# Four edits in one: a crossed rotary key with packed query rotation columns, scans for the trailing sums, LayerNorm moments on ScalarE, and summed squares for the RMS norms

## Chip, cores, metric

The kernel runs on the 8 cores of one Trainium2 chip. Each core computes 4 of the 32 sequences; nothing is exchanged. The metric is the device time of the slowest core, in microseconds (us). All weights and tokens start in device memory, and the output ends there.

## What is computed

For each token of 1024 features, `h = x @ w_in` is split into six parts, 2368 columns in all:

```
x_q, x_kv, k_rope_raw, gate_a, u_pool, gate_b = split(x @ w_in)
q   = rms_norm(x_q) @ w_uq            # 4 heads of 128 plain + 64 rotated columns
k,v = rms_norm(x_kv) @ w_ukv          # 4 heads of 128 + 128
q_rope, k_rope rotated: [t1*cos - t2*sin, t1*sin + t2*cos], k_rope shared by the heads
o   = softmax(causal(q.k + q_rope.k_rope) * scale) @ v
y_a = o * silu(gate_a)
y_b = (trailing mean of u over 2/4/8/16 tokens - u) @ pool_w * pool_scale * silu(gate_b)
x   = layer_norm(alpha * x + concat(y_a, y_b) @ w_out)
```

The sequences have 2048 tokens. RMS norm needs the mean of squares of each token over 512 (q) or 256 (kv) features; LayerNorm needs mean and variance over 1024.

## The kernel before

**Tiling.** A group is 512 tokens of one sequence; there are 16 groups, `n`, and `tg = n % 4` is the place in the sequence. Between projections the tokens lie along the free dimension. All matmuls are bf16 with 128x128 weights and up to 512 moving columns.

**Stages of a group on TensorE**, in program order: (1) the *middle* (list MIDDLE), in which 13 chunks of the input projection (8 matmuls each, L302) alternate with 16 second projections: S0 to S3 keys and S4 to S7 values (2 matmuls each, L322 and L326), and S8 to S15 queries (4 matmuls each, L332; two for each head, one of plain and one of rotation columns). Each result has a PSUM bank of a ring of 8, and a bank is taken again when the engine that reads it is done (`bank_left`). (2) *Attention*: scores (L429 with the plain part, L431 with the rotated one), exponentials on ScalarE (L541), a triangular mask on GpSimd (L279) for the four diagonal blocks of a head, then weighted values (L390), three steps behind the scores. A group has 4·4·(tg+1) such steps. In the last steps the six early chunks (q and kv) of the next group are computed. (3) 16 transposes of the attention output (L448), the q sums of squares of the next group, `ssq_q` (L360: 4 matmuls with a matrix of ones), (4) the *output projection*, 8 half tiles of 8 matmuls (L466); after the first half tile come the kv sums, `ssq_kv` (L366 and L368: 2 wide matmuls and 8 of one column).

**VectorE** takes, in program order: in the middle the LayerNorm scaling of the group before (`finish`, L638 and L642, of the tiles 0 and 1 first), the rotated key (`roped_key`, L597 to L604), `finish` of tile 2, keys, `finish` of tile 3, keys, the rotation table (L683), then trailing sums (`window`, L619 to L631: log2(w) shifted adds over the tokens) between the query parts (`query`, L655 and L658). With tg = 0 all four windows lie in the middle, otherwise two of them lie in attention. In attention it normalises each head (L704, L706) and multiplies the gates (L717, L723). In the output projection it makes the next angle table (L555 to L568), then the residual (L741), the statistics of it (L744), and mean and variance (L748).

**ScalarE** copies and squares the early chunks (L476, L477), takes the logarithm and exponential for the RMS factors (L481 to L488), the inverse deviation of LayerNorm (L493, L495), the sine table (L506, which loads a function table), then evacuates the chunks of the middle (L516 to L530), loads the exponential's table (L532) and computes exponentials. **GpSimd** masks and issues the loads of the next tokens; **SP** issues the other transfers. The order on each engine is fixed by hand; engines meet by semaphores.

At the start `fold_pool` multiplies pool_w into the u columns of w_in (L293), for which a 2 MB transfer (`w_ut`) must be there.

Of the kernel before, what the change touches and what calls it, by code (L numbers as in the profile page):

```python
# [35 lines left out]
NB = 12  # L36
# [6 lines left out]
             (SECOND, 12), (SECOND, 13), (CHUNK, 17), (CHUNK, 18), (SECOND, 14), (SECOND, 15)])  # L43
# [29 lines left out]
def build_nc():  # L73
# [11 lines left out]
    w_uq = din("w_uq", [128, 4, 1024])  # L85
# [11 lines left out]
    with ExitStack() as es:  # L97
# [9 lines left out]
        w_uq_bf = sb("w_uq_bf", [128, 4, 4, 256], BF16)  # L107
# [30 lines left out]
        pws = sb("pws", [128, 2, L], F32)  # L138

        sqkv = pws[:, 0, :].bitcast(BF16)[:, 0:2 * TG].rearrange("p (c t) -> p c t", c=2)  # L140
# [8 lines left out]
        stats = sb("stats", [128, 4, 12], F32)  # L149
        mv = sb("mv", [128, 4, 4], F32)  # L150
# [5 lines left out]
        stg_uq = Kn_flat[:].bitcast(F32).rearrange("p (k c) -> p k c", k=4)  # L156
# [8 lines left out]
        d_win = [sem(f"d_win{i}") for i in range(5)]  # L165
# [40 lines left out]
        v_stat = sem("v_stat")  # L206
        v_mv = sem("v_mv")
# [3 lines left out]
        g_ones = sem("g_ones")  # L211
        g_mask = sem("g_mask")
# [5 lines left out]
        def sync_program(sp):  # L218
# [8 lines left out]
            sp.wait_ge(d_win[1], 16)  # L227
# [5 lines left out]
            sp.wait_ge(d_win[4], 16)  # L233
            for n in range(NG):
# [6 lines left out]
                if n + 1 < NG:  # L241
                    sp.wait_ge(v_kr, 4 * n + 3)
                    sp.dma_start(out=posi, in_=pos_g[n + 1:n + 2, :].broadcast_to([128, TG])).then_inc(d_pos, 16)
                for tt in range(4):
                    sp.wait_ge(v_fin, 8 * n + 2 * tt + 2)
                    sp.dma_start(out=out_t[n, tt], in_=xres[:, tt, :]).then_inc(d_store[tt], 16)
            for tt in range(4):
                sp.wait_ge(d_store[tt], 16 * NG)

        def pool_program(gp):  # L250
# [3 lines left out]
            gp.dma_start(out=w_in_bf[:, XQ + 1:XKV], in_=w_in[:, XQ + 1:XKV]).then_inc(d_win[1], 16)  # L254
            gp.dma_start(out=mats_bf[:], in_=cst_mats).then_inc(d_mats, 16)
            gp.dma_start(out=w_in_bf[:, XKV:U], in_=w_in[:, XKV:U]).then_inc(d_win[2], 16)
            gp.dma_start(out=w_in_bf[:, GA:GB], in_=w_in[:, GA:GB]).then_inc(d_win[3], 16)
            gp.dma_start(out=w_in_bf[:, GB:NCH], in_=w_in[:, GB:NCH]).then_inc(d_win[4], 16)
            gp.memset(smalls[:], 0.0).then_inc(g_small, 1)
            gp.memset(ubuf[:, :, 0:HALO], 0.0).then_inc(g_small, 1)  # L260
            for n in range(NG):
# [7 lines left out]
                if n == 0:  # L269
                    gp.dma_start(out=w_out_bf[:], in_=w_out).then_inc(d_wout, 16)  # L270
                    gp.wait_ge(p_fold, 8)
                    gp.memset(Vaug[:, :, :, 128:129], 1.0).then_inc(g_ones, 1)

                for h in range(4):
                    for j in range(4):
# [4 lines left out]
                                         channel_multiplier=-1).then_inc(g_mask, 1)  # L280

# [541 lines left out]
```

## Time and profile before

| | us |
|---|---|
| median of 3 runs (lowest, highest) | 1412.44 (1388.06, 1483.1) |
| profiled execution | 1388.05 |
| its span on the slowest core | 1386.9 (all cores 1384.3 to 1386.9) |
| TensorE busy | 1325.2 (96%) |
| VectorE busy | 844.0 (61%) |
| ScalarE busy | 694.1 (50%) |
| GpSimd busy | 98.8 (7%) |

The span runs from the first to the last instruction of a core. Busy time is a mean over stages with different limits: what an engine holds up is seen only in the idle time of TensorE, stage by stage. PE is TensorE's matmul side, PEld its weight loads, DVE is VectorE, ACT is ScalarE, POOL is GpSimd.

### The profile page before, as it was taken

The numbers are of one execution on the slowest core, as the hardware profiler recorded it, in microseconds if no ns is written. First come the engines' busy times: TensorE is split into PE (matmuls) and PEld (weight loads), VectorE is DVE, ScalarE is ACT, GpSimd is POOL, SyncE is SP. The second block draws the span as 40 slices with busy tenths as digits, with TensorE's granted clock in tenths as the row PEclk, the third lists the DMA queues.
The fourth block names the chain that finished last, engine by engine and source line by source line (L and its number), as shares of the span: only waits on it lengthen the run. The fifth ranks groups of instructions, "written<-read, shape, count | busy, mean of one in ns | idle before, by whom it ended". The sixth has DMA issues, their size and how long they took to land.

```text
span 1386.9 us, 26446 instructions; the slowest of 8 cores (1384.3 to 1386.9 us)
## 1 busy us (share of the span) xinstructions
PE 1325.2 (96%) x8069; PEld 693.5 (50%) x8224; DVE 844.0 (61%) x1526; ACT 694.1 (50%) x1377; POOL 98.8 (7%) x302
## 2 busy tenths in 40 slices
PE   4899999999999999999999999999999999999995
PEld 1544545546544454644644455464554445455462
DVE  0458576382496848466277766638438694845826
ACT  1343535638534373744834354473663536364481
POOL 1010100100001010000101010010000101000000
PEclk9999999999999999999999999999999999999998
DMA  9961223130131413023023231411113232120301
GB/s 161 230 142 71 69 62 99 32 114 17 32 129 32 129 32 95 36 45 115 2 62 99 62 100 31 130 32 69 62 31 118 44 108 45 69 70 1 122 2 62
DMA packets 27927, 102.75 MB, mean 74 GB/s; under 512 B 3472, under 2 KB 3600, under 8 KB 27024
## 3 DMA queue, kind: packets, MB, share of 16 engines
q1 hardware_dynamic: 22176, 78.17, 17.4%
q0 software_dynamic: 5616, 22.87, 10.1%
q8 instruction: 73, 1.20, 0.4%
q14 instruction: 62, 0.51, 0.1%
HBM read 90.35 MB, written 33.55 MB: 89 GB/s over the span
## 4 chain that ended last, share of the span: by engine, by line
PE 82%; DVE 9%; issue 4%; DMA 3%; ACT 2%; POOL 1%; DVEq 0%; ACTq 0%; POOLq 0%; SPq 0%
PE pb L302 32%; PE pb L466 12%; PE pb L390 9%; PE pb L431 8%; PE pb L429 7%; PE pb L332 6%; PE pb L322 2%; PE pb L326 2%; DVE xres L741 1%; DMA w_in_bf<-w_in 1%; DVE xres L638 1%; DMA Vaug<-w_ut 1%; DVE pws L619 1%; PE pb L448 1%; ACT pT L541 1%
## 5 line engine op out<-in xcount | busy, mean ns | idle before, releaser
L302 PE MATMUL pb<-xT,w_in_bf 128*128 128x512 bf16 x2373 | 553.0, 381 | 25.9 <-DMA xT<-x_tr 16.0
L302 PEld LDWEIGHTS pb<-xT,w_in_bf 128*128 128x128 bf16 x2432 | 234.7, 98 | 298.8 <-issue 32.3
L541 ACT ACTIVATE pT<-pb 128x512 bf16<-128x512 f32 (+3 forms) x640 | 319.0, 534 | 49.7 <-PE pb L431 31.6
L390 PE MATMUL pb<-Vaug,pT 128*128 128x129 bf16 x2176 | 228.1, 220 | 10.2 <-POOL pT L279 7.9
L390 PEld LDWEIGHTS pb<-Vaug,pT 128*128 128x128 bf16 x2176 | 168.5, 98 | 128.2 <-issue 18.4
L466 PE MATMUL pb<-w_out_bf,yT 128*128 128x512 bf16 x995 | 224.3, 379 | 2.0 <-DVE yT L723 0.5
L431 PE MATMUL pb<-qr,kdup 128*128 128x512 bf16 (+3 forms) x639 | 220.7, 347 | 2.6
L704 DVE RECIPROCAL rs<-pb 128x2 f32<-128x2 f32 x128 | 21.8, 170 | 314.2 <-PE pb L390 311.3
L429 PE MATMUL pb<-qn,Kn 128*128 128x512 bf16 (+3 forms) x591 | 203.3, 344 | 0.0
L279 POOL TENSOR_SCALAR_AFFINE_SELECT pT<-pT 128x128 bf16<-128x128 bf16 x256 | 76.9, 313 | 1207.1 <-ACT pT L541 1203.5
L466 PEld LDWEIGHTS pb<-w_out_bf,yT 128*128 128x128 bf16 x1024 | 98.9, 98 | 117.6 <-issue 0.5
L332 PE MATMUL pb<-xq_bf,w_uq_bf 128*128 128x512 bf16 x502 | 120.4, 379 | 0.5
L522 ACT ACTIVATE sgb<-pb 128x512 bf16<-128x512 f32 x64 | 38.2, 597 | 154.1 <-PE pb L302 154.1
L493 ACT ACTIVATE mv<-mv 128x1 f32<-128x1 f32 x64 | 13.0, 203 | 183.6 <-DVE mv L748 183.6
L744 DVE BATCH_NORM_STATS2 stats<-xres 128x6 f32<-128x512 f32 x128 | 88.8, 694 | 13.5 <-DVE xres L741 0.5
L642 DVE SCALAR_TENSOR_TENSOR xres<-xres,mv,lnb_bc 128x1024 f32<-128x1024 f32 x64 | 82.2, 1285 | 12.0 <-DVE xres L638 12.0
L741 DVE SCALAR_TENSOR_TENSOR xres<-xres,pb 128x512 f32<-128x512 f32 x128 | 86.8, 678 | 2.5 <-PE pb L466 1.6
L526 ACT ACTIVATE sga<-pb 128x512 bf16<-128x512 f32 x64 | 38.2, 597 | 91.9 <-PE pb L302 91.9
L638 DVE SCALAR_TENSOR_TENSOR xres<-xres,mv,lng_bc 128x1024 f32<-128x1024 f32 x64 | 81.0, 1266 | 0.5
L332 PEld LDWEIGHTS pb<-xq_bf,w_uq_bf 128*128 128x128 bf16 x512 | 50.1, 98 | 60.4
L619 DVE TENSOR_TENSOR pws<-pws 128x512 f32<-128x512 f32 (+1 forms) x96 | 67.4, 702 | 10.0
L476 ACT ACTIVATE xq_bf<-pb 128x512 bf16<-128x512 f32 x64 | 38.2, 597 | 65.1 <-PE pb L302 62.7
(77 smaller groups left out, 1061.3 us busy)
## 6 DMA issues: line engine op xcount, KB each, us to landing
xres<-x SPq DMA_DIRECT2D x64, 512.0 KB, 8.7
out<-xres SPq DMA_DIRECT2D x64, 512.0 KB, 2.7
xT<-x_tr POOLq DMA_DIRECT2D x32, 512.0 KB, 8.7
scrX<-positions SPq DMA_DIRECT2D x16, 256.0 KB, 9.6
w_in_bf<-w_in POOLq DMA_DIRECT2D x2, 1024.0 KB, 43.4
w_out_bf<-w_out POOLq DMA_DIRECT2D x1, 2048.0 KB, 75.1
Vaug<-w_ut SPq DMA_DIRECT2D x1, 2048.0 KB, 17.7
Kn<-w_uq SPq DMA_DIRECT2D x1, 2048.0 KB, 37.2
```

What stands on the lines that cost most here:

```text
L302: m = pe.matmul(banks[bank][:], lhsT=w_in_bf[:, ORDER[i], kc, :], rhs=xT[:, n % 2, kc, :], start=(kc == 0), stop=(kc == 7))
L332: m = pe.matmul(banks[bank][:], lhsT=w_uq_bf[:, kc, (b - 8) // 2, (b % 2) * 128:(b % 2) * 128 + 128], rhs=xq_bf[:, kc, :], start=(kc == 0) ...
L390: m = pe.matmul(banks[pb][:, g0:g0 + 129], lhsT=pT[:, step % 4, ql * 128:(ql + 1) * 128], rhs=Vaug[:, kb, h, :], start=(kb == 0 and ql % 2 ...
L429: pe.matmul(banks[bank][:, c0:TG], lhsT=Kn[:, h, kb * 128:(kb + 1) * 128], rhs=qn[:, h, c0:TG], start=True, stop=False)
L431: m = pe.matmul(banks[bank][:, c0:TG], lhsT=kdup[:, kb * 128:(kb + 1) * 128], rhs=qr[:, h, c0:TG], start=False, stop=True)
L466: m = pe.matmul(banks[RING[k]][:], lhsT=yT[:, c, tt * 128:(tt + 1) * 128], rhs=w_out_bf[:, c, half * 512:(half + 1) * 512], start=(c == 0) ...
L541: act.activation(out=pT[:, step % 4, c0:TG], in_=banks[s % 4][:, c0:TG], func=AF.Exp, scale=SCALE).then_inc(a_exp, 1)
L619: ve.tensor_tensor(out=dst[:, lo:L], in0=src[:, lo:L], in1=src[:, lo - sh:L - sh], op=ALU.add).then_inc(v_win, 1)
L638: ve.scalar_tensor_tensor(out=xt, in0=xt, scalar=mv[:, tt, 0:1], in1=lng_bc[:], op0=ALU.subtract, op1=ALU.mult).then_inc(v_fin, 1)
L642: ve.scalar_tensor_tensor(out=xt, in0=xt, scalar=mv[:, tt, 2:3], in1=lnb_bc[:], op0=ALU.mult, op1=ALU.add).then_inc(v_fin, 1)
L741: ve.scalar_tensor_tensor(out=xh, in0=xh, scalar=ALPHA, in1=banks[RING[k]][:], op0=ALU.mult, op1=ALU.add).then_inc(v_res, 1)
L744: ve.bn_stats(out=stats[:, tt, half * 6:(half + 1) * 6], in_=xh).then_inc(v_stat, 1)
```

## The change

- **Queries.** w_uq is laid out with 6 column blocks instead of 8: the rotation columns of all four heads, without the swapped copy, fill two blocks. `rope_queries` makes from one such bank two heads, each with two products (bank rows x table rows 0 to 63, bank rows x table rows 64 to 127), four VectorE instructions a bank. The key takes over the crossing: its lower half is [difference, sum], its upper half [sum, -difference]. NS = 14 second projections instead of 16.
- **Order of the middle.** The last two gate chunks stand before the last two query projections; the start of attention waits for query 1's evacuation and step 3 for query 3's.
- **Squares.** `add_squares` on GpSimd adds q's four squares in three additions and kv's two in one; ssq_q is then one matmul, ssq_kv one wide and four narrow ones, and it moves behind the second half tile.
- **Trailing sums.** For windows of 4, 8 and 16 one scan (add the token, subtract the one that leaves) with a carried last value; for 2 one subtraction. The halo is copied once a group.
- **Moments.** The residual instruction also gives its sums; the mean, the sum of squared differences, logarithm and exponential run on ScalarE. bn_stats and bn_aggr go. `normalise` of tiles 0 and half of tile 1 moves into the output projection.
- **Gates.** Two gate products follow the window of 4, two follow at the old place.
- **Start and end.** Three w_in transfers become six; the last output tile is normalised and stored in halves.

```diff
-        w_uq_bf = sb("w_uq_bf", [128, 4, 4, 256], BF16)
+        w_uq_bf = sb("w_uq_bf", [128, 4, 6, 128], BF16)
...
-             (SECOND, 12), (SECOND, 13), (CHUNK, 17), (CHUNK, 18), (SECOND, 14), (SECOND, 15)])
+             (CHUNK, 17), (CHUNK, 18), (SECOND, 12), (SECOND, 13)])
...
+            def add_squares(n):
+                for c in range(2):
+                    gp.wait_ge(a_chunk, NA * n + 2 * c + 2)
+                    gp.tensor_tensor(out=sq_bf[:, 2 * c, :], in0=sq_bf[:, 2 * c, :], in1=sq_bf[:, 2 * c + 1, :], op=ALU.add).then_inc(g_sq, 1)
+                gp.wait_ge(g_sq, 4 * n + 2)
+                gp.tensor_tensor(out=sq_bf[:, 0, :], in0=sq_bf[:, 0, :], in1=sq_bf[:, 2, :], op=ALU.add).then_inc(g_sq, 1)
+                gp.wait_ge(a_chunk, NA * n + 6)
+                gp.tensor_tensor(out=sqkv[:, 0, :], in0=sqkv[:, 0, :], in1=sqkv[:, 1, :], op=ALU.add).then_inc(g_sq, 1)
...
             def ssq_q(n):
-                for c in range(4):
-                    pe.wait_ge(a_chunk, NA * n + c + 1)
-                    m = pe.matmul(banks[Q_BANK][:], lhsT=ones, rhs=sq_bf[:, c, :], start=(c == 0), stop=(c == 3))
-                m.then_inc(p_ssq, 1)
+                pe.wait_ge(g_sq, 4 * n + 3)
+                pe.matmul(banks[Q_BANK][:], lhsT=ones, rhs=sq_bf[:, 0, :], start=True, stop=True).then_inc(p_ssq, 1)
...
             def moments(n):
                 for tt in range(4):
-                    act.wait_ge(v_mv, 4 * n + tt + 1)
-                    act.activation(out=mv[:, tt, 2:3], in_=mv[:, tt, 1:2], func=AF.Ln, bias=LN_EPS, scale=1.0).then_inc(a_ln, 1)
+                    act.wait_ge(v_res, 8 * n + 2 * tt + 2)
+                    act.activation(out=spare[:, 0:2], in_=sums[:, tt, :], func=AF.Copy, scale=-1.0 / 1024,
+                                   accum_out=mv[:, tt, 0:1]).then_inc(a_ln, 1)
+                    act.wait_ge(a_ln, 16 * n + 4 * tt + 1)
+                    act.activation(out=spare[:], in_=xres[:, tt, :], func=AF.Square, bias=mv[:, tt, 0:1], scale=1.0,
+                                   accum_out=mv[:, tt, 1:2]).then_inc(a_ln, 1)
...
-                    ve.tensor_tensor(out=dst[:, lo:L], in0=src[:, lo:L], in1=src[:, lo - sh:L - sh],
-                                     op=ALU.add).then_inc(v_win, 1)
...
+                ve.tensor_tensor_scan(out=run, data0=token, data1=left, initial=0.0 if first else wlast[:, g:g + 1],
+                                      op0=ALU.add, op1=ALU.subtract).then_inc(v_win, 1)
...
+            def rope_queries(n, pair):
+                bank = banks[bank_of(SECOND, 9 + pair)]
+                ve.wait_ge(p_second, NS * n + 9 + pair + 1)
+                for a in range(2):
+                    rows = bank[64 * a:64 * a + 64, :]
+                    ve.tensor_tensor(out=qr[0:64, 2 * pair + a, :], in0=rows, in1=tabT[0:64, :], op=ALU.mult).then_inc(v_second, 1)
+                    ve.tensor_tensor(out=qr[64:128, 2 * pair + a, :], in0=rows, in1=tabT[64:128, :],
+                                     op=ALU.mult).then_inc(v_second, 1)
...
                         ve.scalar_tensor_tensor(out=xh, in0=xh, scalar=ALPHA, in1=banks[RING[k]][:], op0=ALU.mult,
-                                                op1=ALU.add).then_inc(v_res, 1)
-                        ve.wait_ge(v_res, 8 * n + k + 1)
-                        ve.bn_stats(out=stats[:, tt, half * 6:(half + 1) * 6], in_=xh).then_inc(v_stat, 1)
...
+                                                op1=ALU.add, accum_out=sums[:, tt, half:half + 1]).then_inc(v_res, 1)
+                    if tt == 1:
+                        normalise(n, 0, 0)
+                    if tt == 2:
+                        normalise(n, 0, 1)
+                        normalise(n, 1, 0)
```

## Rows read from the trace of the kernel before

**Rows 1.** The page: busy time and share by engine, the chain's shares.
```profile
PE 1325.2 (96%) x8069; PEld 693.5 (50%) x8224; DVE 844.0 (61%) x1526; ACT 694.1 (50%) x1377; POOL 98.8 (7%) x302
PE 82%; DVE 9%; issue 4%; DMA 3%; ACT 2%; POOL 1%; DVEq 0%; ACTq 0%; POOLq 0%; SPq 0%
```
**Rows 2.** Windows of group 4: middle, output projection; PE, PEld, DVE, ACT, POOL busy.
```profile
383.20:416.00 32.80, 32.64 (x151) 14.87 (x153) 29.92 (x46) 12.64 (x21) 0.00 (x0) 1.00 0.41 137
438.00:452.40 14.40, 14.29 (x73) 6.66 (x74) 12.64 (x24) 3.72 (x12) 0.00 (x0) 1.00 0.00 1
```
**Rows 3.** Timeline, PE, two query projections and the next chunk: start, length, instruction.
```profile
405.63 1.89 PE L332 MATMUL pb<-xq_bf,w_uq_bf 128*128 128x512 bf16 x8
407.36 1.89 PE L302 MATMUL pb<-xT,w_in_bf 128*128 128x512 bf16 x8
```
**Rows 4.** Timeline, end of attention in group 5.
```profile
510.62 0.59 ACT L477 ACTIVATE sq_bf<-pb 128x512 bf16<-128x512 f32 x1
513.88 1.41 DVE L723 TENSOR_TENSOR yT<-pb,sga 128x512 bf16<-128x512 bf16 x4 [2.91 <-PE pb L448]
514.27 1.03 PE L360 MATMUL pb<-sq_bf,mats_bf 128*128 128x512 bf16 x4
515.14 1.89 PE L466 MATMUL pb<-w_out_bf,yT 128*128 128x512 bf16 x7
516.86 0.38 PE L366 MATMUL pb<-pws,mats_bf 128*128 128x512 bf16 x1
517.50 1.24 PE L466 MATMUL pb<-w_out_bf,yT 128*128 128x512 bf16 x5
```
**Rows 5.** Timeline, the last group.
```profile
1356.87 1.42 DVE L723 TENSOR_TENSOR yT<-pb,sga 128x512 bf16<-128x512 bf16 x4 [0.17 <-DVE on L706]
1357.99 13.76 PE L466 MATMUL pb<-w_out_bf,yT 128*128 128x512 bf16 x62 [0.54 <-DVE yT L723]
1382.69 1.28 DVE L642 SCALAR_TENSOR_TENSOR xres<-xres,mv,lnb_bc 128x1024 f32<-128x1024 f32 x1 [0.17 <-DVE xres L638]
```
**Rows 6.** Timeline, GpSimd's masks, alone and beside shifted adds.
```profile
417.47 1.19 POOL L279 TENSOR_SCALAR_AFFINE_SELECT pT<-pT 128x128 bf16<-128x128 bf16 x4 [56.56 <-ACT pT L541]
493.56 1.51 POOL L279 TENSOR_SCALAR_AFFINE_SELECT pT<-pT 128x128 bf16<-128x128 bf16 x3 [0.15 <-ACT pT L541]
```
**Rows 7.** Timeline, group 4: middle and start of attention.
```profile
383.19 8.80 PE L302 MATMUL pb<-xT,w_in_bf 128*128 128x512 bf16 x40
383.49 0.67 DVE L741 SCALAR_TENSOR_TENSOR xres<-xres,pb 128x512 f32<-128x512 f32 x1
387.25 0.72 ACT L506 ACTIVATE tabT<-tabu,cols 128x512 f32<-128x512 f32 x1
390.52 0.68 DVE L597 TENSOR_TENSOR scrX<-pb,tabT 128x512 f32<-128x512 f32 x1
400.65 0.68 DVE L683 TENSOR_TENSOR tabT<-tabT,rinvq 128x512 f32<-128x512 f32 x1
415.99 0.38 PE L429 MATMUL pb<-qn,Kn 128*128 128x512 bf16 x1
417.67 0.68 DVE L658 TENSOR_TENSOR qr<-pb,tabT 128x512 bf16<-128x512 f32 x1
418.60 0.39 PE L390 MATMUL pb<-Vaug,pT 128*128 128x129 bf16 x4 [1.36 <-POOL pT L279]
```
**Rows 8.** Groups of instructions by line and shape: busy, mean ns, idle before.
```profile
L642 DVE SCALAR_TENSOR_TENSOR xres<-xres,mv,lnb_bc 128x1024 f32<-128x1024 f32 x64 | 82.2, 1285 | 12.0 <-DVE xres L638 12.0
L619 DVE TENSOR_TENSOR pws<-ubuf 128x512 f32<-128x512 f32 x16 | 11.1, 691 | 3.7 <-DVE on L706 3.7
```
**Rows 9.** The same view, ScalarE, the narrowest and the widest exponential.
```profile
L541 ACT ACTIVATE pT<-pb 128x512 bf16<-128x512 f32 x448 | 255.8, 597 | 48.7 <-PE pb L431 31.1 <-PE pb L390 1.9
L541 ACT ACTIVATE pT<-pb 128x128 bf16<-128x128 f32 x64 | 18.0, 281 | 0.0
```
**Rows 10.** The chain in order of time: the transfer ahead of the fold.
```profile
23.19 17.71 DMA Vaug<-w_ut
```

More of the change, by code:

```diff
@@ L164, in build_nc @@
         d_mats = sem("d_mats")
-        d_win = [sem(f"d_win{i}") for i in range(5)]
+        d_win = [sem(f"d_win{i}") for i in range(8)]
         d_wout = sem("d_wout")
@@ L614, in window @@
-                for st in range(g + 1):
-                    if st > 0:
-                        ve.wait_ge(v_win, n_win)
-                    dst = pws[:, st % 2, :]
-                    lo += sh
-                    ve.tensor_tensor(out=dst[:, lo:L], in0=src[:, lo:L], in1=src[:, lo - sh:L - sh],
-                                     op=ALU.add).then_inc(v_win, 1)
+                w, first = POOL_W[g], n % NTG == 0
+                token = ubuf[:, g, HALO:L]
+                left = ubuf[:, g, HALO - w:L - w]
@@ new lines, in window @@
+                if w == 2:
+                    ve.tensor_tensor(out=yT[:, 4 + g, :], in0=ubuf[:, g, HALO - 1:L - 1], in1=token,
+                                     op=ALU.subtract).then_inc(v_win if first else v_pooled, 1)
+                    if first:
+                        n_win += 1
+                        ve.wait_ge(v_win, n_win)
+                        ve.memset(yT[:, 4 + g, 0:1], 0.0).then_inc(v_pooled, 1)
+                    return n_win
+                run = pws[:, g % 2, :]
+                ve.tensor_tensor_scan(out=run, data0=token, data1=left, initial=0.0 if first else wlast[:, g:g + 1],
+                                      op0=ALU.add, op1=ALU.subtract).then_inc(v_win, 1)
@@ L621, in window @@
+                n_win += 1
+                ve.wait_ge(v_win, n_win)
+                if n % NTG < NTG - 1:
+                    ve.tensor_copy(out=wlast[:, g:g + 1], in_=run[:, TG - 1:TG]).then_inc(v_win, 1)
                     n_win += 1
-                    src, sh = dst, sh * 2
-                if n % NTG == 0:
+                if first:
+                    ve.tensor_tensor(out=run[:, 0:HALO], in0=run[:, 0:HALO], in1=poolc[:, g, :], op=ALU.mult).then_inc(v_win, 1)
+                    n_win += 1
@@ new lines, in window, with normalise @@
+                return n_win
+            def normalise(n, tt, step):
+                xt = xres[:, tt, :]
+                if step == 0:
+                    ve.wait_ge(a_ln, 16 * n + 4 * tt + 2)
+                    if n == 0 and tt == 0:
+                        ve.wait_ge(d_ln, 32)
+                    ve.scalar_tensor_tensor(out=xt, in0=xt, scalar=mv[:, tt, 0:1], in1=lng_bc[:], op0=ALU.add,
+                                            op1=ALU.mult).then_inc(v_fin, 1)
+                else:
+                    ve.wait_ge(v_fin, 8 * n + 2 * tt + 1)
+                    ve.wait_ge(a_ln, 16 * n + 4 * tt + 4)
+                    ve.scalar_tensor_tensor(out=xt, in0=xt, scalar=mv[:, tt, 1:2], in1=lnb_bc[:], op0=ALU.mult,
+                                            op1=ALU.add).then_inc(v_fin, 1)
@@ L709, in vector_program @@
                         ve.wait_ge(v_on, k)
[L710 to L718 removed]
+                    if tg > 0 and h == 0:
+                        n_win = window(n, 0, 2, n_win)
+                    if tg > 0 and h == 1:
+                        n_win = window(n, 1, 3, n_win)
+                        pool_gate(n, 3, 1)
+                        pool_gate(n, 2, 2)
+                    if h == (2 if tg > 0 else 3):
+                        pool_gate(n, 0, 3)
+                        pool_gate(n, 1, 4)
                 for tt in range(4):
```

205 lines of the change are left out of this document (108 added, 97 removed).

## The prediction

> **What bounds the kernel.** I read the busy times and the chain of waits first. TensorE is busy 96% of the span and holds 82% of the chain [rows 1]; the other engines matter only where TensorE waits for them. The windows by stage then show that this holds inside the stages: in the middle of group 4 TensorE works 32.64 of 32.80 us, in the output projection 14.29 of 14.40 [rows 2]. VectorE is nearly as full in that middle, 29.92 us, and in the projection 12.64. So a matmul taken out of these stages shortens the kernel by its own pace as long as VectorE, ScalarE and GpSimd keep up, and VectorE's margin in the middle is what I have to work out.
>
> **Fewer query matmuls.** Eight matmuls of 512 columns go in each of 16 groups. Their pace is the distance between starts, not the 379 ns of a record: eight of them take 407.36 − 405.63 = 1.73 us [rows 3]. 16 x 1.73 = **27.7 us**, all on the path.
>
> **ssq_q.** Four matmuls take 514.27 to 514.92 by that pace plus one, so 15 groups could gain 3 x 0.216 each (the first group's lie ahead of the wait for the fold, where a gain is lost). But the output projection also waits for the second gate product after the transposes. In the last group, where no ssq_q stands between, it starts 1357.99 − 1356.87 = 1.12 us after VectorE begins these products [rows 5]. In group 5 they begin at 513.88 [rows 4], so it can start at 515.00, against 515.14 now. 15 x 0.14 = **2.1 us**.
>
> **ssq_kv.** The sums take 517.50 − 516.86 = 0.64 us [rows 4] and are halved: 15 x 0.32 = **4.8 us**. Behind the second half tile its banks are still free in time, since the logarithm of kv is wanted only before half tile 6, some 7 us later.
>
> **GpSimd's additions.** The last square of q ends at 510.62 + 0.59 = 511.21 [rows 4]. Behind it now stand two dependent additions before ssq_q may run. The trace has no GpSimd addition. Bounds for one: from below one mask, 1.19/4 = 0.30 us [rows 6], from above two reads of four times its elements, 2 x 4 x 0.30 = 2.4. I take 4 x 0.30 = 1.2, the count of elements. With an estimated 0.7 us for three handovers the chain is 3.1 us. It may be 515.00 − 0.22 − 511.21 = 3.6 us long before the output projection slips. Booked at nothing; what hides it is two early chunks, the transposes and the wait for the gate product. A mask beside VectorE's shifted adds takes 1.51/3 = 0.50 us, not 0.30 [rows 6]; in the 4 groups with tg = 0 gate products stand beside the second addition's start, which could cost some tenths each. The next tokens' load, queued behind the additions, leaves some 9 us later and is wanted a group later, 69 us or more; nothing.
>
> **VectorE in the middle.** Times are from the start of the middle, 383.19 [rows 7]. The last residual ended at 384.16, the sine began at 387.25 and ended at 387.97, or +4.8. ScalarE's new chain per tile is a copy, a square over 1024, a logarithm, an exponential. The square, from 281 ns at 128 and 597 at 512 columns [rows 9], is 0.597 + 512 x 0.00082 = 1.02 us. Against VectorE's statistics (0.69 + 0.21 us before) that makes the sine end at about +5.3. VectorE now has only one scaling pass (1.28 [rows 8]) ahead of the rotated key, so it waits for the sine: key at +5.3, where it began at 390.52 = +7.3. From the key's start to the table's product took 400.65 − 390.52 = 10.1 us [rows 7]; the key's extra pass (0.68) and the small negation add 1.0. The table's product ends at 5.3 + 11.1 + 0.7 = +17.1. Then the window of 16: the scan is not in the trace; from below it costs one shifted add, 0.69 [rows 8], from above I set two passes, 1.38, and take this, because two operations are chained in it. With the small copies and the combining pass 2.6 us: +20.0. Query 0 waits for its matmuls (+20.1) and ends at +20.7. Four half-height products for two heads at 0.68 and some 0.05 of handover, 2.9 us: +24.0. Window of 8, 2.6: +26.6. Second pair, +29.5; query 1, +30.1. Attention now begins at 415.99 − 383.19 − 1.73 = +31.07 [rows 7]. **Margin 1.0 us.** Queries 2 and 3 end about 0.9 us after that start, and step 3 wants them 1.3 us after it (1.0 with tg = 0, where its scores are early anyway). Booked at nothing, with a thin cover.
>
> **Start of attention with tg = 0.** The first weighted values wait for all query parts. In group 4 the last one ended at 417.67 + 0.68 = 418.35 and the matmul started at 418.60; the view names GpSimd, whose first mask had been done since about 417.8 [rows 7]. Now query 3 ends near 416.9 in that time scale, and ScalarE and the mask decide: some 0.4 us in each of four groups. **1.7 us.** The window of 4 and two gates then end about 4 us after the start, where head 0's sums come due; nothing.
>
> **Output projection.** Statistics leave VectorE (8 x 0.69), three scaling passes (3 x 1.28 [rows 8]) come in: it is less loaded than before. ScalarE has room there: 3.72 us busy of 14.4 [rows 2], plus four chains of some 2 us.
>
> **Start.** The w_in parts arrive singly, so TensorE begins earlier, but the fold still waits for w_ut, which is issued behind the same bytes, at 23.19, and takes 17.7 us [rows 10]. Nothing; bounds −2 to +3 us.
>
> **End.** Before, the last pass began at 1382.69 and ended at 1383.97, 26.0 us after the projection's start [rows 5]. Now: last half tile ready at 13.9; VectorE, delayed by the scalings of tiles 0 and 1, ends the residuals at 16.2; tile 2's two passes end at 18.9; ScalarE's chain for tile 3 is done by then; four half passes end at 21.9. **4.1 us.**
>
> Sum: 27.7 + 2.1 + 4.8 + 1.7 + 4.1 = 40.4 us, against the profiled execution's 1388.05 (span 1386.9). That gives **1348 us**. The profiled execution equals the lowest of the three runs shown, 24 us under their median of 1412; my number is for an execution like the profiled one.
>
> **Rivals.**
> - *GpSimd's chain is late* (1382 us). At the upper bound, 2.4 us an addition, the chain is 5.5 us, 1.9 over its room: 15 x 1.9 = 28, plus the 2 and more that contention costs with tg = 0, up to 34. For it: the room is short and a mask beside VectorE took two thirds longer. Against: that bound pays each element twice. Chance 0.12.
> - *VectorE is late at the start of attention* (1368 us). If accumulated sums, half-height products or scans take 2.3 us more than I put, 1.3 is left after the margin: 15 x 1.3 = 20 us given back. For it: 29.92 of 32.80 us busy [rows 2]. Against: half a dozen prices would have to be off together. Chance 0.12.
> - *The residual with its sum runs at half pace* (slower). Its place is the output projection: 8 passes of 1.28 instead of 0.67 us [rows 7, 8] put 4.9 us on VectorE. The room there is small, as it starts behind the angle table, so the last residual, the sine and everything behind come 3.5 to 5 us later. Less the margin of 1.0 that costs 2.5 to 4 us in 15 groups, 38 to 60 us. It cancels the gain at 40.4/15 + 1.0 = 3.7 us of lateness, and gives 1408 at the long end. For it: this form is nowhere in the trace. Against: a plain pass with two fp32 operands in SBUF runs 1024 elements in 1.285 us. Chance 0.06. The Trainium skill, in "Vector Engine (DVE) Microarchitecture Reference", section "Points that are easy to get wrong", says that such an instruction with two non-bf16 SBUF sources halves its throughput because no port is left for the accumulator. By that rule the scaling passes would be slow already; the trace disagrees for them (1.285 us for 1024), and the residual's second source is PSUM.
> - *The start gains too* (1344 us and below), within the forecast's own range.
>
> **Chances.** The forecast, 1338 to 1361, has 0.70. What a measurement of this kernel tells from no change is about 2%: 28 us, so faster ends at 1360. Faster 0.71, within 2% 0.22 (both same-side rivals, and the rival of the residual where it only cancels), slower 0.07. The range 1338 to 1372 holds the forecast and the late VectorE; the other two lie above it.
>
> **What would show it.** Right: 4 records of L332's kind fewer for each of two banks a group, the middle 31.1 us from first chunk to first score, no idle time ahead of the scores. GpSimd's chain wrong: idle TensorE ahead of the one ssq_q matmul, released by GpSimd's addition. VectorE wrong: idle TensorE ahead of a group's first or fourth score, released by a query product. Residual wrong: L741's successor near 1.2 us instead of 0.68. The forecast falls if these idle times sum to over 12 us.

## The result and the profile after

The changed kernel takes **1346.36 us**, the median of ten executions, beside 1400.87 for the kernel before on the same chip. The ratio is **0.9695, 95% interval 0.9683 to 0.9707**. (In some executions of either kernel one die shows a lower granted clock and a longer time; the ratio leaves them out, and without them the kernel before takes about 1388 us.) The profiled execution took 1345.16 us. First the page of the changed kernel: span, busy time by engine, and the chain's shares.

```profile
span 1344.1 us, 26219 instructions; the slowest of 8 cores (1343.1 to 1344.1 us)
...
PE 1293.2 (96%) x7968; PEld 673.4 (50%) x7968; DVE 775.0 (58%) x1432; ACT 790.4 (59%) x1633; POOL 177.2 (13%) x369
...
PE 93%; DMA 3%; issue 1%; ACT 1%; DVE 1%; POOL 1%; ACTq 0%; DVEq 0%; POOLq 0%; SPq 0%
```

Beside [rows 1], VectorE lost 69 us of work, ScalarE gained 96 and GpSimd 78. TensorE's share of the busy time is the same 96%, but it holds 93% of the chain instead of 82%, and VectorE 1% instead of 9%: VectorE hardly stands in the path now. The windows of group 4, middle and output projection, show where TensorE's time went (length, then PE, PEld, DVE, ACT, POOL busy):

```profile
374.67:405.75 31.08, 31.08 (x145) 14.11 (x144) 25.70 (x41) 14.06 (x25) 0.00 (x0) 1.00 0.47 139
427.43:441.56 14.13, 14.13 (x70) 6.46 (x71) 11.80 (x25) 8.13 (x24) 2.28 (x3) 1.00 0.53 87
```

TensorE is busy for all of both; [rows 2] had 32.80 and 14.40. VectorE's busy time fell from 29.92 to 25.70 in the middle. To place the whole gain, I took from both timelines the first matmul of each stage and summed the distances, in us:

| stage | before | after | difference | forecast |
|---|---|---|---|---|
| start, to the first score | 84.1 | 82.9 | −1.2 | −1.7 |
| middle, 15 groups | 493.3 | 466.2 | −27.1 | −26.0 |
| attention, 16 | 535.5 | 536.0 | +0.5 | −1.7 |
| transposes to projection, 16 | 28.4 | 22.9 | −5.5 | −2.1 |
| projections but the last, 15 | 216.7 | 211.9 | −4.8 | −4.8 |
| last projection to the end | 28.9 | 24.2 | −4.7 | −4.1 |
| span | 1386.9 | 1344.1 | −42.8 | −40.4 |

### The profile page after: what moved, and what is told of

Same layout as the page of the kernel before. It is cut to its first block, busy times and chain, and to the rows that moved or that the text cites. A ratio compares the mean times of both kernels' runs of the same rounds, so it can differ in the third digit from the quotient of the medians.

```text
span 1344.1 us, 26219 instructions; the slowest of 8 cores (1343.1 to 1344.1 us)
## 1 busy us (share of the span) xinstructions
PE 1293.2 (96%) x7968; PEld 673.4 (50%) x7968; DVE 775.0 (58%) x1432; ACT 790.4 (59%) x1633; POOL 177.2 (13%) x369
## 3 DMA queue, kind: packets, MB, share of 16 engines
q8 instruction: 71, 1.16, 0.4%
## 4 chain that ended last, share of the span: by engine, by line
PE 93%; DMA 3%; issue 1%; ACT 1%; DVE 1%; POOL 1%; ACTq 0%; DVEq 0%; POOLq 0%; SPq 0%
PE pb L326 38%; PE pb L487 17%; PE pb L411 9%; PE pb L450 8%; PE pb L452 8%; PE pb L356 6%; PE pb L350 2%; PE pb L346 2%; DMA w_in_bf<-w_in 1%; DMA Vaug<-w_ut 1%; ACT pT L569 1%; PE pb L469 1%; PE pb L317 1%; POOL pT L301 1%; PE pb L387 0%
## 5 line engine op out<-in xcount | busy, mean ns | idle before, releaser
L450 PE MATMUL pb<-qn,Kn 128*128 128x512 bf16 (+3 forms) x640 | 222.1, 347 | 0.0
L809 DVE SCALAR_TENSOR_TENSOR xres<-xres,pb 128x512 f32<-128x512 f32 x128 | 84.1, 682 | 30.6 <-PE pb L487 30.5
L356 PE MATMUL pb<-xq_bf,w_uq_bf 128*128 128x512 bf16 x384 | 90.7, 379 | 0.0
L687 DVE SCALAR_TENSOR_TENSOR xres<-xres,mv,lnb_bc 128x1024 f32<-128x1024 f32 x63 | 80.8, 1283 | 5.6 <-DVE xres L682 5.6
L682 DVE SCALAR_TENSOR_TENSOR xres<-xres,mv,lng_bc 128x1024 f32<-128x1024 f32 x63 | 80.6, 1280 | 0.7 <-ACT spare L517 0.2
L517 ACT ACTIVATE spare<-xres,mv 128x1024 bf16<-128x1024 f32 x64 | 73.5, 1148 | 5.9
L450 PEld LDWEIGHTS pb<-qn,Kn 128*128 128x128 bf16 x640 | 62.6, 98 | 14.4 <-issue 1.4
L452 PEld LDWEIGHTS pb<-qr,kdup 128*128 128x128 bf16 x640 | 62.6, 98 | 8.5
L558 ACT ACTIVATE ubuf<-pb 128x512 f32<-128x512 f32 x64 | 36.3, 591 | 47.5 <-PE pb L326 47.5
```

The costliest lines, as they stand in the source:

```text
L356: m = pe.matmul(banks[bank][:], lhsT=w_uq_bf[:, kc, b - 8, :], rhs=xq_bf[:, kc, :], start=(kc == 0), stop=(kc == 3))
L450: pe.matmul(banks[bank][:, c0:TG], lhsT=Kn[:, h, kb * 128:(kb + 1) * 128], rhs=qn[:, h, c0:TG], start=True, stop=False)
L452: m = pe.matmul(banks[bank][:, c0:TG], lhsT=kdup[:, kb * 128:(kb + 1) * 128], rhs=qr[:, h, c0:TG], start=False, stop=True)
L517: act.activation(out=spare[:], in_=xres[:, tt, :], func=AF.Square, bias=mv[:, tt, 0:1], scale=1.0, accum_out=mv[:, tt, 1:2]).then_inc(a_ln, 1)
L682: ve.scalar_tensor_tensor(out=xt, in0=xt, scalar=mv[:, tt, 0:1], in1=lng_bc[:], op0=ALU.add, op1=ALU.mult).then_inc(v_fin, 1)
L687: ve.scalar_tensor_tensor(out=xt, in0=xt, scalar=mv[:, tt, 1:2], in1=lnb_bc[:], op0=ALU.mult, op1=ALU.add).then_inc(v_fin, 1)
```

## The experiments

Unless another kernel is named, each is the changed kernel with one edit. "Theory" is throughout: **TensorE sets the pace, and the rest of the change is what lets the other engines keep up with a shorter middle stage.** The rival: the shorter matmul list gives its gain by itself. A middle stage is counted from its first matmul to the group's first score.

### 1. The shorter matmul list alone

The kernel before, with only the packed rotation columns, the crossed key and the middle stage's new order; statistics, shifted adds, squares and end as before.

```diff
                 query(n, 0)
+                rope_queries(n, 0)
                 n_win, n_halo = window(n, 2, 1, n_win, n_halo)
+                rope_queries(n, 1)
                 query(n, 1)
```

> The kernel before with one part of the change: packed rotation columns, crossed key, four half-height products a bank, and the new order of the middle. Scans, moments, squares, gates, start and end stay as before. Theory (TensorE sets the pace only while VectorE keeps up): VectorE's path to query 1 is, from the rows of before, +18.1 +1.0 (key) for the table's product, 4.3 window of 16, 0.6, 2.9 first pair, 3.4 window of 8, 2.9 second pair, 0.6: +34.1 us, against +31.1 for TensorE. Each middle then lasts about 34 us instead of 32.85, so this part alone makes the kernel slower: 1400 to 1412 us. Rival (a matmul less is worth its pace anyway): middle 31.1 us, 1360 us.

Measured: 1413.87 us, ratio 1.0179 (1.0162 to 1.0196), **slower than before** by 1.8%, with 27.7 us of matmuls gone. TensorE's waits for VectorE (waiting for whom: us, times, longest):

```profile
PE pb L432 <- DVE qn L664: 35.9, 19, 2.7
PE pb L305 <- DVE Kn L658: 12.4, 15, 1.0
```

L432 is the score, L305 a chunk of the projection. The theory holds, though the time is 2 us past the range expected. Without VectorE's relief the middle is 33.9 to 34.8 us instead of 32.8 to 33.0, 19.6 us more in 15 groups: the extra passes of the crossed key and the half-height products overrun what was left. The attention stages grew by 8.3 us too, nearly all of it in the four groups with tg = 0 and in group 5. The second row I had not expected; it comes back below.

### 2. Shifted adds instead of scans

```diff
-                ve.tensor_tensor_scan(out=run, data0=token, data1=left, ...)
+                for st in range(g + 1):
+                    ve.tensor_tensor(out=dst[:, lo:L], in0=src[:, lo:L],
+                                     in1=src[:, lo - sh:L - sh], op=ALU.add)
```

> The changed kernel with its scans replaced by the shifted adds of before (window of 2, halo copy and gates stay as changed). Theory: the windows of 16 and 8 get 1.6 and 0.8 us longer in the middle; query 1 ended 1.24 us before the first score in the changed kernel (404.51 against 405.75), so 1.2 us of each middle comes on TensorE's path: middle 32.2 us, 1346 + 16 x 1.2 = 1364 us. Rival (VectorE's work in the middle is covered, scans save nothing on the path): 1346 us.

Measured: 1364.58 us, ratio 0.9828 (0.9811 to 0.9844), as expected: the scans are worth 18 us. The middles sum to 482.7 us instead of 466.2, which is VectorE's time ahead of query 1; another 1.6 lie in the attention stages. TensorE's wait for it:

```profile
PE pb L450 <- DVE qn L709: 17.5, 19, 1.3
```

### 3. The squares summed on TensorE

GpSimd's additions go, and the ones matmuls read four and two operands again.

```diff
-                pe.wait_ge(g_sq, 4 * n + 3)
-                pe.matmul(banks[Q_BANK][:], lhsT=ones, rhs=sq_bf[:, 0, :], start=True, stop=True)
+                for kc in range(4):
+                    m = pe.matmul(banks[Q_BANK][:], lhsT=ones, rhs=sq_bf[:, kc, :], ...)
```

> The changed kernel without GpSimd's additions: four matmuls for q's squares, two wide and eight narrow for kv's after the first half tile, as before. By the stages of the changed kernel (transposes to output projection 1.39 instead of 1.75 us, projection 14.13 instead of 14.45) it should be 15 x (0.36 + 0.32) = 10 us slower: 1356.5. By the prediction's own term for ssq_q (0.14 a group, the gate product decides) it would be 7 us: 1353. If GpSimd's additions cost VectorE something elsewhere, less than either.

Measured: 1356.25 us, ratio 0.9769 (0.9749 to 0.9788). The additions are worth 9.9 us, and not the 6.9 of the prediction's terms (2.1 and 4.8): the transposes' stages sum to 28.2 us instead of 22.9, the projections' to 240.9 instead of 236.1. So the forecast's 2.1 for ssq_q was the term that was too small.

### 4. The statistics back on VectorE

```diff
+                finish(n - 1, 0)
+                finish(n - 1, 1)
-                normalise(n - 1, 1, 1)
                 roped_key(n)
```
and the statistics stand in the residual loop, as before, with the old end.

> The changed kernel with LayerNorm's statistics on VectorE as before, both scaling passes of tiles 0 and 1 ahead of the rotated key, and the end as before. Theory: the rotated key starts at +7.3 instead of +5.6 in the middle, 1.75 later, of which 1.24 is margin: 0.5 us x 15 = 8 us, plus the end's 4.7: 1359 us. Rival (the moments matter only at the end): 1351 us.

Measured: 1387.68 us, ratio 0.9993 (0.9984 to 1.0003): the whole gain is gone, and it took 29 us more than I expected. The wait is not at the score, where my margin was, but at a chunk of the projection, twice in each of 15 groups:

```profile
PE pb L323 <- DVE Kn L681: 31.5, 30, 1.4
```

L681 is the key's scaling. The middle stage goes round eight banks, so chunks 13 and 14, in places 14 and 17 of the list MIDDLE, need the banks that keys 0 and 2, in places 6 and 9, leave. (The expectation of experiment 5 calls them the eleventh and twelfth bank; by the list they are these.) I had worked with **one** deadline of VectorE, the first score. There is an earlier one. The timeline of the changed kernel has it in view:

```profile
374.67 8.80 PE L326 MATMUL pb<-xT,w_in_bf 128*128 128x512 bf16 x40
...
379.42 0.72 ACT L533 ACTIVATE tabT<-tabu,cols 128x512 f32<-128x512 f32 x1
380.24 0.69 DVE L625 TENSOR_TENSOR scrX<-pb,tabT 128x512 f32<-128x512 f32 x1 [3.25 <-ACT tabT L533]
...
386.35 1.28 DVE L699 TENSOR_TENSOR Kn<-pb,rinvkv 128x512 bf16<-128x512 f32 x2
...
389.35 1.89 PE L326 MATMUL pb<-xT,w_in_bf 128*128 128x512 bf16 x8
...
390.20 1.28 DVE L699 TENSOR_TENSOR Kn<-pb,rinvkv 128x512 bf16<-128x512 f32 x2
...
391.94 1.24 PE L326 MATMUL pb<-xT,w_in_bf 128*128 128x512 bf16 x5
...
403.82 0.69 DVE L705 TENSOR_TENSOR qn<-pb,rinvq 128x512 bf16<-128x512 f32 x1
...
405.75 0.38 PE L450 MATMUL pb<-qn,Kn 128*128 128x512 bf16 x1
```

L699 twice is keys 0 and 1, then 2 and 3. Key 2 is done at 390.20 + 0.68 = 390.88, and the chunk that needs its bank starts at 391.94: 1.06 us, or some 0.9 with the handover. Query 1 is done at 404.5, 1.24 us ahead of the first score; the handover takes 0.25 of that, the distance in every group of experiment 2, where the score waits for query 1, so 1.0 is left. With the statistics on VectorE the last residual of group 5 ends 2.4 us after the middle's start (1.1 in the changed kernel), two full normalisations stand ahead of the rotated key, and the keys come 3.2 us later than in the changed kernel. In group 5 TensorE waits 0.9 us for key 0's bank and then 1.1 for key 2's; over 15 groups that is the row's 31.5.

### 5 and 6. Three passes of no use, ahead of the keys and behind them

```diff
+                for k in range(3):
+                    ve.tensor_tensor(out=on[:, k, :], in0=tabT[:], in1=tabT[:], op=ALU.mult)
                 ve.wait_ge(a_rms, 6 * n + 6)
                 key(n, 0)
```
and, in the other kernel, the same two lines behind `key(n, 3)`.

> The changed kernel with three passes of no use (128x512, f32 in, bf16 out, about 0.6 us each when queued behind one another) on VectorE right ahead of key 0 in every group. Theory: VectorE has two deadlines in the middle stage. The eleventh and twelfth bank of the middle order come free with keys 0 and 2, of which key 2 has about 0.9 us to spare, and the first score needs query 1, which has 1.24. Passes ahead of the keys meet the first: 1.8 less 0.9 is 0.9 a group, times 15 is 13.5, so 1359 to 1361, and the wait shows at a chunk of the projection, on key 2. Rival (one deadline, the first score): 0.6 a group, 1355, and the wait shows at the score. Second rival (any pass counts): 27 more, 1373.

> The changed kernel with the same three passes right behind key 3, ahead of the table product. Only query 1's deadline is met: 1.8 less 1.24 is 0.56 a group, times 15 is 8.4, so 1354 to 1356, the wait at the first score, on query 1 (Theory and first rival agree here; the difference to the passes ahead of the keys, 5 us, is what tells them apart). Second rival: 1373.

Measured: 1361.26 us (ratio 0.9809, 0.9791 to 0.9826) ahead of the keys, 1347.80 (0.9715, 0.9699 to 0.9730) behind them. The same 1.8 us of VectorE work cost 15 us in one place and 1.4 in the other. TensorE's waits, first with the passes ahead, then with the passes behind:

```profile
PE pb L326 <- DVE Kn L699: 11.8, 15, 1.1
PE pb L450 <- DVE qn L705: 1.1, 3, 0.4
```
```profile
PE pb L450 <- DVE qn L705: 3.8, 7, 0.9
```

Ahead of the keys the middle became 31.98 us in 12 of 15 groups, 0.90 longer, the figure expected (32.05 to 32.61 in the other three): the keys' deadline is real and has 0.9 us. Behind the keys I missed: 8.4 expected, 1.4 found. Of the 1.8 us only 1.4 reach query 1 in group 4 (its start moves from 29.15 to 30.57 us behind the middle's) and 1.2 in group 5 (28.92 to 30.11); the rest went where VectorE had been idle, waiting for query 0 and the rotation columns. And the 1.24 us to spare was group 4's, one with tg = 0: less the handover of 0.25 it is 0.99, so 1.42 costs 0.43, and its middle is 31.51 us. Group 5 has 1.47, or 1.22 less the handover, and pays nothing for its 1.19. A margin read at the last link must have the idle time of the links before it added.

### 7. One more addition in GpSimd's chain

```diff
+                gp.wait_ge(g_sq, 5 * n + 3)
+                gp.tensor_tensor(out=sq_bf[:, 0, :], in0=sq_bf[:, 0, :], in1=sq_bf[:, 2, :], op=ALU.add)
```

> The changed kernel with one more addition in GpSimd's chain for q's squares (the third operand is added twice, so q's norm is another). In the changed kernel the last addition ends 0.42 us ahead of the ones matmul that reads it, and the projection behind it waits another 0.24 us for the gate product. One more is 1.15 + 0.14 us. Theory (the chain is serial and has 0.4 to 0.7 to spare): 0.6 to 0.9 us a group, times 15, so 1355 to 1359. Rival (the chain is hidden anyway): 1346. Rival (it had no room): 1365.

Measured: 1356.84 us, ratio 0.9781 (0.9766 to 0.9797), 10.5 more than the changed kernel. Each of the 15 transposes' stages ahead of another group is 2.09 to 2.28 us instead of 1.39 to 1.51, and the timeline shows the chain and who waits:

```profile
427.00 1.15 POOL L276 TENSOR_TENSOR sq_bf<-sq_bf 128x512 bf16<-128x512 bf16 x1 [2.58 <-ACT sq_bf L500]
...
428.29 1.15 POOL L278 TENSOR_TENSOR sq_bf<-sq_bf 128x512 bf16<-128x512 bf16 x1
...
429.59 1.16 POOL L280 TENSOR_TENSOR sq_bf<-sq_bf 128x512 bf16<-128x512 bf16 x1
...
430.89 0.38 PE L385 MATMUL pb<-sq_bf,mats_bf 128*128 128x512 bf16 x1 [0.81 <-POOL sq_bf L280]
```

An addition comes every 1.29 us. Of its 1.29 us some 0.7 reach TensorE, so the change runs with about half a microsecond to spare here; the rival in which this chain was late was near.

### 8. The fold's weights loaded alone

GpSimd issues the gates' weights, the next tokens and the output weights only once w_ut has landed, its first additions of squares ahead of that wait.

```diff
+            add_squares(0)
+            gp.wait_ge(d_fold, 48)
+            gp.dma_start(out=w_in_bf[:, GA:GB], in_=w_in[:, GA:GB]).then_inc(d_win[6], 16)
+            gp.dma_start(out=w_in_bf[:, GB:NCH], in_=w_in[:, GB:NCH]).then_inc(d_win[7], 16)
```

> The changed kernel in which GpSimd issues the loads of the gates' weights, the next tokens and the output weights only once the fold's weights have landed. In the changed kernel those 2 MB take 17.9 us beside the others, and TensorE idles 4.8 us ahead of the fold. Theory (the transfer shares the queues' bandwidth): it lands 4 to 6 us earlier, the fold begins at 38 instead of 42.5, and the time is 1341 to 1343. Rival (the transfer is limited by itself or by the loads that SP has issued behind it): 1346. Rival on the other side: the gates' weights come late for the middle stage, which waits for them, 1348 or more.

Measured: **1338.37 us**, ratio 0.9647 (0.9632 to 0.9662), 8 us below the changed kernel and 3 below the theory. The fold in the timeline of the changed kernel:

```profile
42.52 10.05 PE L317 MATMUL pb<-qn,Vaug 128*128 128x128 f32 x64 [4.77 <-DVE qn L602]
```

The window over it (the granted clock is the number behind GpSimd's), and then the chain's row of the transfer that it waits for (start, length):

```profile
42.50:52.60 10.10, 10.05 (x64) 9.88 (x64) 4.84 (x7) 0.00 (x0) 0.00 (x0) 0.72 1.01 230
```
```profile
23.41 17.87 DMA Vaug<-w_ut
```

The same three in this kernel, whose slowest core is another (3 instead of 7): timeline, window, and the transfer in the list of issues (count, size, us to landing):

```profile
37.81 7.31 PE L318 MATMUL pb<-qn,Vaug 128*128 128x128 f32 x64
```
```profile
37.80:45.20 7.40, 7.32 (x65) 7.12 (x63) 4.84 (x7) 0.96 (x2) 0.88 (x2) 1.00 1.02 270
```
```profile
Vaug<-w_ut SPq DMA_DIRECT2D x1, 2048.0 KB, 11.6
```

Two gains. The transfer lands 6 us sooner and the fold begins 4.7 us earlier. And the same 64 matmuls (in f32, the only ones of the kernel that are not bf16) take 7.3 us instead of 10.05: the granted clock over them is 1.00 instead of 0.72, so part of the fold in the changed kernel ran at the lower of the clock's two levels (1.2 GHz), behind 4.8 us in which TensorE did nothing. On all eight cores the fold takes 8.75 to 10.05 us in the changed kernel, behind idle times of 3.1 to 6.8, and 7.31 to 7.38 here, behind 0 to 1.2.

That the idle time just ahead of the fold lowered the clock is not shown, and other cores speak against it as the sole cause. These are the windows over the fold on core 0 of the kernel before, behind 3.38 us of idle TensorE, and on core 6 of experiment 12, behind 0.31:

```profile
42.55:49.94 7.39, 7.38 (x64) 7.19 (x64) 4.84 (x7) 0.00 (x0) 0.00 (x0) 1.00 1.05 225
```
```profile
36.72:44.87 8.15, 8.15 (x64) 7.96 (x64) 4.84 (x7) 1.37 (x2) 1.98 (x4) 0.90 1.02 276
```

The first is fast behind a long wait, the second slower behind almost none. So of the 8 us the earlier landing is shown; how safely the faster fold comes with it stays open.

### 9. The statistics on VectorE, keys first

The kernel of experiment 4, with the normalisations of tiles 2 and 3 moved behind key 3.

```diff
-                finish(n - 1, 2)
...
                 key(n, 2)
                 key(n, 3)
+                finish(n - 1, 2)
+                finish(n - 1, 3)
```

> The kernel with the statistics on VectorE once more, with the normalisations of tiles 2 and 3 moved behind key 3, so that the keys no longer wait for them; VectorE does the same passes in a group. Theory (the keys' banks were the deadline that made it 1388): the waits for keys go, and what is left is query 1, which ends 32.2 us after the middle stage's start at VectorE's pace, so that the first score comes at 32.3 instead of 31.08: 1.2 a group, times 15 is 18, and the old end's 4.4, on 1346: 1367 to 1372. Rival (VectorE's total work sets the group, wherever it stands): 1385 to 1388.

Measured: 1376.52 us, ratio 0.9910 (0.9879 to 0.9941). Neither number was hit. The waits for keys are gone, and this one is left:

```profile
PE pb L447 <- DVE qn L687: 24.1, 18, 2.2
```

Moving the same passes gave back 11 us, so the keys' banks did cost, and the rival (the place doesn't matter) is out. But they were not all of the difference: seven groups run the middle in 32.34 to 32.46 us, as expected, the others in 32.55 to 33.43. In five of these eight the rotated key begins 9.05 to 9.31 us behind the middle's start instead of 8.78, and in the three with tg = 0 VectorE takes 0.45 us more between the table's product and query 1; what delays the rotated key I did not settle.

### 10 to 12. The short groups' last window and gates

In groups with tg = 0 the window of 4 and two gates stand ahead of head 0's division. On top of experiment 8 I moved them behind head 0's, and then behind head 2's.

```diff
-                    n_win = window(n, 1, 3, n_win)
-                    pool_gate(n, 3, 1)
-                    pool_gate(n, 2, 2)
...
-                    if tg > 0 and h == 1:
+                    if h == (1 if tg > 0 else 0):
```
(in the second, `else 2`.)

> The kernel with the fold's weights loaded alone (1338.4) in which the last pooling window and two gate products of a short group stand behind head 0's division instead of ahead of it, as they did before the change's order in the longer groups. Theory (VectorE's passes beside the first masks slow these: 1.92 us for four against 1.19): the first weighted values come 0.1 to 0.4 us earlier in four groups, 0.4 to 1.6 in all, 1337 to 1338. Rival (the masks' pace is hidden behind the scores): 1338.4. Rival on the other side: the passes now stand beside head 1's division, which head 3's weighted values wait for, 1339 or more.

> The kernel with the window and the two gate products of a short group behind head 2's division, where VectorE was idle for 3.5 us (behind head 0's, they held up head 2's division, and a chunk of the next group waited 2.6 us for its bank, four times 2 to 3.3 us). Theory: that wait is gone and the first masks keep their pace, so the first weighted values come 0.4 us earlier than with the passes ahead of head 0: 1336.8, and a short group's attention stage 19.8 to 20.0 us. Rival (the passes end beside GpSimd's additions of the squares, which slow them, and the first gate product of the transposed stage comes late): 1338 to 1341.

> The kernel with the fold's weights loaded alone and the short groups' window behind head 2, a second time, for more undisturbed runs. By the attention stages' sum (534.3 us against 536.0) it is 1.7 us ahead of the kernel with the loads alone, so 1336.7; if the difference of the stages is given back elsewhere, 1338.4.

Behind head 0: 1348.37 us, ratio 0.9704 (0.9664 to 0.9743), 10 us **slower** than experiment 8. The rival on the other side held, through another buffer than I named: the passes delay the divisions of heads 1 and 2, and the next group's first early chunk, which takes its bank from head 2's division, waits for it, as TensorE's waits show.

```profile
PE pb L327 <- DVE on L769: 10.0, 4, 2.6
```

Behind head 2, where VectorE had been idle for 3.5 us: 1336.38 us at best and 1339.85 in the profiled execution, without a ratio on record, and the second time **1336.43 us**, ratio **0.9631 (0.9616 to 0.9645)**. The four short groups' attention took 19.94, 19.77, 19.76 and 19.76 us, against 20.39, 20.17, 20.18 and 20.17 in experiment 8. This is the fastest version.

## Why the prediction was right, and where it was not

1348 was forecast, 1346.4 measured; the sum was 40.4 us, the span lost 42.8. The mechanism held: TensorE's work was the path, and the other engines kept up. That the total is so close is in part luck, since two terms missed in opposite directions: ssq_q gave 3.4 us more than booked, attention 2.2 less. By its own steps:

**Query matmuls.** 27.7 forecast, 28.3 measured. The 15 later groups lost 1.81 us each in the middle, the 1.73 of the matmuls and short waits that had stood there; TensorE is now busy in all of it. The first group lost 1.2 up to its first score, since its fold began 0.4 us later than before (42.52 against 42.14) and took 10.05 us instead of 9.95.

**VectorE in the middle.** Booked at nothing, and nothing it was. The rotated key came 5.57 us after the middle's start (forecast 5.3), the table product at 16.73 (ended 17.4; forecast 17.1), query 1 ended at 29.8 (forecast 30.1, so 1.24 instead of 1.0 to spare). The forecast's 30.1 has two additions in it that come out too high: 17.1 + 2.6 is 19.7, not 20.0, which the wait for query 0's matmuls covers, and 20.7 + 2.9 is 23.6, not 24.0. Without the second the forecast would have been 29.7 and 1.4, a little on the other side of the measured values. The groups by line and shape of the changed kernel give the prices that the trace of before did not have (busy, mean ns, idle before):

```profile
L660 DVE TENSOR_TENSOR_SCAN pws<-ubuf,wlast 128x512 f32<-128x512 f32 x36 | 46.2, 1284 | 8.2 <-DVE tabT L745 4.1 <-DVE on L772 3.7
...
L660 DVE TENSOR_TENSOR_SCAN pws<-ubuf 128x512 f32<-128x512 f32 x12 | 14.7, 1221 | 1.2 <-DVE tabT L745 1.1
...
L714 DVE TENSOR_TENSOR qr<-pb,tabT 64x512 bf16<-64x512 f32 x64 | 44.0, 688 | 4.6 <-PE pb L356 3.1
...
L809 DVE SCALAR_TENSOR_TENSOR xres<-xres,pb 128x512 f32<-128x512 f32 x128 | 84.1, 682 | 30.6 <-PE pb L487 30.5
L809 DVE DVE_READ_ACCUMULATOR xres<-xres,pb 128x1 f32 x128 | 10.5, 82 | 0.0
...
L517 ACT ACTIVATE spare<-xres,mv 128x1024 bf16<-128x1024 f32 x64 | 73.5, 1148 | 5.9
...
L276 POOL TENSOR_TENSOR sq_bf<-sq_bf 128x512 bf16<-128x512 bf16 x32 | 37.2, 1161 | 79.6 <-ACT sq_bf L498 79.6
```

The scan is near my upper bound of 1.38, at 1.22 to 1.28 us, where a plain pass takes 0.68. The Trainium skill ("DVE: opcode table, instruction layouts, handler registers and perf-mode slots", section "Datapath and trigger behaviour") says that the built-in scan runs at half throughput; the trace agrees. Half the partitions cost a full pass, as assumed. What the step overlooked is the keys' banks: it checked one deadline where there are two, and the one it missed was the tighter (1.06 us against 1.24 in group 4, 0.9 against 1.0 with the handovers). The result does not show that; experiments 4, 5 and 9 do. That the change met it was luck of this step.

**ssq_q.** 2.1 forecast, 5.3 to 5.5 measured. This is the mis-sized term. The step took the wait for the gate products from the last group, 1.12 us from their start, and applied it to all. The timeline of the changed kernel in group 5:

```profile
501.06 1.06 PE L469 MATMUL pb<-mats_bf,on 128*128 128x128 bf16 x16
501.55 1.42 DVE L790 TENSOR_TENSOR yT<-pb,sga 128x512 bf16<-128x512 bf16 x4 [2.91 <-PE pb L469]
...
501.95 0.38 PE L383 MATMUL pb<-sq_bf,mats_bf 128*128 128x512 bf16 x1
...
502.45 3.61 PE L487 MATMUL pb<-w_out_bf,yT 128*128 128x512 bf16 x16
```

The projection begins 0.90 us after the products do, where it was 1.26 before [rows 4], and the products begin at the same distance behind the transposes as before. So its start is 1.39 us behind the transposes' instead of 1.76, and 15 x 0.36 = 5.4. The 1.12 itself was a value of the core that was read: in the last group of the kernel before two of the eight cores have 1.12, the profiled one among them, and six have 0.90, as on core 1:

```profile
1354.56 1.42 DVE L723 TENSOR_TENSOR yT<-pb,sga 128x512 bf16<-128x512 bf16 x4 [0.17 <-DVE on L706]
...
1355.46 4.91 PE L466 MATMUL pb<-w_out_bf,yT 128*128 128x512 bf16 x22 [0.32 <-DVE yT L723]
```

With 0.90 the step's own sum would have been 515.14 - 514.78 = 0.36 us a group, the measured one. The changed kernel has the same two values in its last group, 1.12 on two cores and 0.90 on six; why they differ is open.

**ssq_kv.** 4.8 forecast, 4.8 measured (14.45 to 14.13 us in each projection).

**GpSimd's additions.** An addition takes 1.15 to 1.16 us (taken 1.2, bounds 0.3 and 2.4) and nothing waits for it except once, at the very start. Experiment 7 shows how little was left. The next tokens' load behind them cost nothing.

**Attention with tg = 0.** 1.7 us forecast; these four groups gave 0.2, and the four behind them lost 0.8. The handover that the step named was right, and a contention covered it. In the timeline of the changed kernel the first four masks of group 4 stand beside VectorE's scan and combining pass:

```profile
407.23 1.92 POOL L301 TENSOR_SCALAR_AFFINE_SELECT pT<-pT 128x128 bf16<-128x128 bf16 x4 [44.38 <-ACT pT L569]
...
408.28 0.39 PE L411 MATMUL pb<-Vaug,pT 128*128 128x129 bf16 x4 [1.15 <-POOL pT L301]
```

Four masks take 1.92 us instead of 1.19 [rows 6], so the first weighted values come 2.53 us after the first score, against 2.61 before [rows 7]. With the passes elsewhere they come after 2.13, as in experiment 12, where the first score of group 4 is at 399.28:

```profile
400.76 1.19 POOL L302 TENSOR_SCALAR_AFFINE_SELECT pT<-pT 128x128 bf16<-128x128 bf16 x4 [44.38 <-ACT pT L570]
...
401.41 0.39 PE L412 MATMUL pb<-Vaug,pT 128*128 128x129 bf16 x4 [0.75 <-POOL pT L302]
```

In experiments 11 and 12 the attention stages of the four groups lose 1.7 us by that, the forecast amount; in experiment 10 the masks are as fast, and the late divisions cost more.

**Start and end.** The start was booked at nothing and lost 0.4 us in the fold. The end gave 4.7 instead of 4.1: from the last projection's start, 1319.88, to the end it is 24.2 us (28.9 before).

**The rivals.** VectorE late at the scores did not happen; it is what experiments 1, 2 and 9 show when one of the reliefs is missing. GpSimd late did not happen. The residual at half pace, which would have cancelled the gain, did not happen: 682 ns with the sum, against 678 without it in the kernel before, and a separate read of the accumulator of 82 ns that lies beside the next pass. Two residuals back to back start 0.60 us apart (374.50 and 375.10). The rule of the Trainium skill that I had set against it ("Vector Engine (DVE) Microarchitecture Reference", section "Points that are easy to get wrong") speaks of two sources in SBUF; here one is in PSUM, so the residual's row does not test it. The scaling passes, with two such sources and no sum, take 1280 and 1283 ns for 1024 elements, the residual's pace for each element and not half of it; for these the trace disagrees with the rule.

## What to carry to other kernels

Where matmuls are taken out of a stage that is full, the engine that was nearly full beside it must be relieved by as much: here the same cut took 27 us out of the middle stages with that relief, and made the kernel 25 slower without it. Look for every deadline of that engine, above all the buffer that a matmul far behind is going to need, and give each its margin with the idle time of the links ahead of it added; the place of a pass can count more than its length (15 us against 1.4). At the start, hold back the loads that the next stage does not wait for: that was worth 8 us here.

## What the runs showed of the hardware

- GpSimd and VectorE slow each other. Four 128x128 masks took 1.92 us beside VectorE's scan and 1.19 alone. In the other direction two bf16 gate products took 2.50 us beside GpSimd's additions and 0.84 elsewhere, while the additions stayed at 1.15 to 1.16 (timeline of the changed kernel, group 4):

```profile
408.92 0.84 DVE L722 TENSOR_TENSOR yT<-yT,sgb 128x512 bf16<-128x512 bf16 x2
...
423.90 1.15 POOL L276 TENSOR_TENSOR sq_bf<-sq_bf 128x512 bf16<-128x512 bf16 x1 [2.58 <-ACT sq_bf L498]
424.12 2.50 DVE L722 TENSOR_TENSOR yT<-yT,sgb 128x512 bf16<-128x512 bf16 x2 [0.62 <-ACT sq_bf L498]
```

The Trainium skill ("SBUF — State Buffer", section "SBUF: two separate sides") says that a GpSimd instruction that reads SBUF and a VectorE instruction with two inputs in SBUF take one pair of ports in turns, each for its whole length. These rows agree in so far as VectorE's gate, with two such inputs, waits while the additions keep their length; that it is this port, no run here tests.

- An accumulated sum costs a separate read: 82 ns on VectorE, 186 ns on ScalarE (at both places where it sums).
- A cumulative scan over 512 elements takes 1.28 us with its initial value in a tile and 1.22 with a constant one, about two plain passes.
- The fold's 64 f32 matmuls take 7.31 to 7.38 us at a granted clock of 1.00 and up to 10.05 at 0.72. In the changed kernel all eight cores had the longer fold, behind 3.1 to 6.8 us without a matmul; but 3.4 us of idle went with 7.38 us on two cores of the kernel before, and 0.3 with 8.15 on one of experiment 12, so the idle time just ahead does not decide it alone.
